# Key stage of a hybrid decoder layer: prior rows sent a second time already turned, key weights split by channel halves, ADA chunks 8 to 15 behind the key stage

## The chip, the cores and the metric

One Trainium2 chip; the kernel is one program that runs on its 8 cores, each with its own block of 128 prompt rows and its own sample sequence. No core talks to another. The metric is the device time of the slowest core in microseconds (us). Three runs of the kernel before gave 439.44, 440.02 and 440.25 us; the median is 440.02 us.

## The reference, cut to what matters

One layer of a decoder, for a prompt of 1024 rows and for 8 sample sequences of 4 rows, all in float32:

```python
def _layer(x, c, conv_prev, C0, n0, m0, w_ada, b_ada, g1n, g2n, w_in, ...):
    mod = (jax.nn.silu(c) @ w_ada + b_ada)[:, None, :]
    sh1, sc1, gt1, sh2, sc2, gt2 = jnp.split(mod, 6, axis=-1)
    h = _rmsnorm(x, g1n) * (1 + sc1) + sh1
    mix, new_conv, C1, n1, m1 = _mixer(h, ...)      # z = h @ w_in, gated conv, mLSTM over all earlier rows, @ w_out
    x = x + gt1 * mix
    h = _rmsnorm(x, g2n) * (1 + sc2) + sh2
    x = x + gt2 * (jnp.square(jax.nn.relu(h @ w_up)) @ w_down)
```

`w_ada` is 1024 x 6144, `w_in` 1024 x 8200, `w_out` 1024 x 1024, `w_up` and `w_down` 1024 x 4096 and back: some 100 MB of weights that every core reads. The mLSTM state that a block of rows needs is a weighted sum over all rows before it, so every core computes the keys and the input and forget gates of up to 7 blocks of prior rows (7 x 128) by itself.

## The kernel before

TensorE is called PE here, VectorE DVE, ScalarE ACT, GpSimd POOL; SP is the queue that issues the loads.

**Order.** One list of events (`schedule()`, L71) is walked by each engine's program, and each engine does the part of an event that it has. An engine works in strict program order; semaphores join the engines. So the list fixes the order on every engine, and the SP queue has a list of loads of its own, `STREAM` (L107), also in strict order. Weights come as chunks of 1 MiB into ten slots (`RAW`, `RAWN = 10`); a chunk is issued when what stood in its slot has been used.

**The first stage** (`ada` 0 to 3). The modulation vector comes out of 24 chunks of `w_ada`, two to a step q of 512 columns: 16 instructions a chunk on PE (L599), a copy of the row by ACT (`AROW`, L924), four transposes (`turned`, L576), and a sum and an addition on DVE (L1160, L1162). Steps 0 and 1 give the scale `sc1`, from which DVE makes the gain `A1` (L1167); steps 2 and 3 give the shift.

**The key stage.** For each prior block j of 128 rows (`XP[:, j]`, 0.5 MiB, channels in the free dimension): ACT squares the rows and takes the root (`xrow`, L941, L942), DVE takes the reciprocal and scales the rows in place (L1184, L1185); PE turns the scaled rows with 8 transposes into two PSUM banks (`xturn`, L576, tile XP); ACT writes the high part of the turned rows times `A1` (`turned_hi`, L951), DVE the low part (`turned_lo`, L1190), both into `XT`, which has two buffers; PE multiplies them with the key weights, which were split into a high and a low part as well (`WKH`, `WKL`), in three products per channel tile, 24 matmuls of 512 columns a block (`kpass`, L674 to L676), and does 16 small gate products (L684, L685). DVE takes the result out (`KP`, L1202). The key weights come as two chunks by heads: chunk K0 has heads 0 and 1 of all channels, K1 has heads 2 and 3. DVE makes the high part of K0 (L1131), ACT that of K1 (L903), DVE both low parts (L1138). Block 0 is done in two halves by heads, with matmuls of 256 columns (L650, L653, L656).

Between the blocks PE does `ada` chunks 4 to 13, the statistics of the own rows (`ownsq`: ACT L912, POOL L541, PE L582), the two key chunks for the own rows (`lin K`, L879), the first gate rows (L632) and a bias (`keybias`, L639).

**After the key stage** come the linear maps of the own rows, 1 MiB and 32 instructions a chunk (L879), with `ada` 14 to 23 between them, the decays (`decaymm`, L697 on), the weighted keys (`kw`), eight products `G` over the prior rows (L719 to L721), and then only own rows to the end.

Of the kernel before, what the change touches and what calls it, by code (L numbers as in the profile page):

```python
# [24 lines left out]
F32 = mybir.dt.float32  # L25
# [27 lines left out]
UNBIASED = 5  # L53
# [17 lines left out]
def schedule():  # L71

    ev = [("silu", 0), ("xrow", 0), ("ada", 0), ("xturn", 0), ("ada", 1), ("ada", 2), ("turned", 0), ("ada", 3), ("turned", 1),
          ("khi", 0), ("xsplit", 0), ("khi", 1), ("klo", 0), ("xrow", 1), ("klo", 1), ("xsplit", 1), ("kpass", 0), ("xrow", 2), ("ownsq", 0),
          ("xsplit", 2), ("xrow", 3), ("kpass", 1), ("ownx", 0), ("ada", 4), ("ada", 5), ("xturn", 3), ("xsplit", 3), ("xrow", 4), ("kpass", 2),
          ("turned", 2), ("ada", 6), ("ada", 7), ("xturn", 4), ("xsplit", 4), ("xrow", 5), ("kpass", 3),
          ("turned", 3), ("ada", 8), ("ada", 9), ("h", 0), ("xturn", 5), ("xsplit", 5), ("xrow", 6), ("kpass", 4),
          ("turned", 4), ("lin", "K", 0), ("firstrows", 0), ("lin", "K", 1), ("xturn", 6), ("keybias", 0),
          ("ada", 10), ("ada", 11), ("xsplit", 6), ("kpass", 5),
          ("turned", 5), ("ada", 12), ("ada", 13), ("kpass", 6), ("turned", 6)]  # L80
    ev += [("gout", 0), ("lin", "Q", 0), ("gates", 0), ("ada", 14), ("ada", 15), ("lin", "Q", 1), ("turned", 7), ("decay", 0),
           ("ada", 16), ("ada", 17), ("decaymm", 0), ("lin", "XC", 0), ("turned", 8)]
# [47 lines left out]
SLOTS = slots()  # L130

# [49 lines left out]
def build():  # L181
# [13 lines left out]
    x_prior_d = din("x_prior", [NPRI, P, D])  # L195
    small_d = din("small", [P, SMALL])
# [59 lines left out]
    RSX = sb("RSX", [P, NPRI])  # L256
    GSS = sb("GSS", [H, 2 * NS])
# [145 lines left out]
    x_rows = [PS[:, 4 + k // 4, (k % 4) * P:(k % 4 + 1) * P] for k in range(KT)]  # L403
# [15 lines left out]
    with es, nc.Block() as block:  # L419

        @block.sync
        def _(sp):
            sp.dma_start(FIXED[:], small_d).then_inc(S("small_in"), 16)
            for ev in STREAM:
                if ev[0] == "rows":
                    sp.dma_start(XP[:, ev[1], :], x_prior_d[ev[1]]).then_inc(xp_in[ev[1]], 16)
                elif ev[0] == "own":
# [16 lines left out]
        def _(pool):  # L444
# [109 lines left out]
            def reload(_):  # L554
# [3 lines left out]
                pool.wait_ge(S("scale_done"), 2)  # L558
# [9 lines left out]
        def _(pe):  # L568
# [15 lines left out]
            def ada(a):  # L584
# [57 lines left out]
            def first_keys():  # L642

                k_out, x = heads(kp_ps[0]), XT[:, 0]
                for g in range(2):
                    pair = slice(2 * g, 2 * g + 2)
                    pe.wait_ge(S("wk_hi0" if g == 0 else "wk_hi1"), 2)
                    for k in range(KT):
                        pe.wait_ge(S("ht_hi"), k + 1)
                        mm(k_out[:, pair], x[:, k, 0, :], WKH[:, pair, k, :], start=k == 0, stop=False)  # L650
                    for k in range(KT):
                        pe.wait_ge(S("ht_lo"), k + 1)
                        mm(k_out[:, pair], x[:, k, 1, :], WKH[:, pair, k, :], start=False, stop=False)  # L653
                    pe.wait_ge(S("wk_lo"), 2 * g + 2)
                    for k in range(KT):
                        mm(k_out[:, pair], x[:, k, 0, :], WKL[:, pair, k, :], start=False, stop=k == KT - 1)  # L656
                    if g == 0:
                        turn_prior(1)

            def kpass(j):  # L660

                k_out, x = kp_ps[j % 2], XT[:, j % 2]
                if j == 0:
                    first_keys()
                else:
                    pe.wait_ge(S("ht_lo"), KT * (j + 1))
                    if j == 6:
                        pe.wait_ge(S("gate_read"), 1)
                    if j == 5:
                        pe.wait_ge(S("bkb_done"), 1)  # L670
                    if j >= 2:
                        pe.wait_ge(S("k_out"), j - 1)
                    for k in range(KT):
                        mm(heads(k_out), x[:, k, 0, :], WKH[:, :, k, :], start=k == 0, stop=False)  # L674
# [850 lines left out]
```

## Time and profile before

| | before |
|---|---|
| median of 3 runs | 440.02 us |
| the profiled execution, its own time | 440.06 us |
| its span (slowest core, core 4) | 438.3 us |
| spans of the 8 cores | 436.2 to 438.3 us |
| mean granted TensorE clock of the cores | 0.982 to 0.990 |
| PE busy | 412.4 us (94%), 3399 instructions |
| DVE busy | 121.3 us (28%) |
| ACT busy | 114.9 us (26%) |
| POOL busy | 52.6 us (12%) |
| DMA | 104.36 MB, mean 238 GB/s |

Busy is the time in which an engine had an instruction at work. The span runs from the first to the last instruction; the profiled execution took 1.8 us more than that. PE is idle for 25.9 us in all, and nearly all of it lies in the first 34 us and in the last 12 us. A granted clock of 1.00 means 2.4 GHz for TensorE, 0.50 means 1.2 GHz.

### The profile page before, as it was taken

What the parts mean: (1) busy time and instruction counts of PE and PEld (TensorE: products, weight loads), DVE (VectorE), ACT (ScalarE), POOL (GpSimd) and SP (SyncE); (2) the same over time, 40 slices, a digit from 0 to 9 for tenths busy, and PEclk for the clock granted to TensorE, in tenths of its full rate; (3) what the DMA queues carried; (4) which work ended last, traced back from release to release, by engine and by line L of the source; (5) the groups of instructions that cost most, each with busy time, mean ns of one, the idle gap of its engine ahead of it and who ended that gap; (6) DMA issues with size and microseconds to landing.
All of it is one profiled execution on the core that took longest, in us unless ns stands there. A gap on an engine that the chain in (4) does not pass through costs nothing.

```text
span 438.3 us, 8734 instructions; the slowest of 8 cores (436.2 to 438.3 us)
## 1 busy us (share of the span) xinstructions
PE 412.4 (94%) x3399; PEld 376.4 (86%) x3399; DVE 121.3 (28%) x343; ACT 114.9 (26%) x295; POOL 52.6 (12%) x68
## 2 busy tenths in 40 slices
PE   0759999999999999999999999999999999999993
PEld 0349778978799788889999989999999999999993
DVE  1064735020377153310500022332122222100002
ACT  3054635021450541201211334013232222000001
POOL 0002000050070000000480310211200000001011
PEclk9978999999999999999999999999999999999999
DMA  8999999797899993333955776889999999994001
GB/s 216 333 323 330 333 342 333 238 281 194 250 327 345 342 348 120 96 97 103 279 158 182 216 230 197 272 211 251 345 309 289 284 285 301 281 295 135 1 1 49
DMA packets 16440, 104.36 MB, mean 238 GB/s; under 512 B 1792, under 2 KB 2832, under 8 KB 4624
## 3 DMA queue, kind: packets, MB, share of 16 engines
q1 hardware_dynamic: 15728, 101.67, 74.7%
q0 software_dynamic: 672, 2.14, 1.8%
q8 instruction: 28, 0.46, 0.4%
q14 instruction: 12, 0.10, 0.1%
HBM read 102.19 MB, written 1.61 MB: 237 GB/s over the span
## 4 chain that ended last, share of the span: by engine, by line
PE 91%; DMA 5%; ACT 1%; SPq 1%; issue 1%; DVE 1%; DVEq 0%; ACTq 0%
PE PS L879 56%; DMA RAW<-w_k 5%; PE PS L599 4%; PE PS L576 4%; PE PS L757 3%; PE PS L719 3%; PE PS L720 3%; PE PS L721 3%; PE PS L674 3%; PE PS L675 3%; PE PS L676 2%; PE PS L685 1%; PE PS L684 1%; SPq L435 1%; PE PS L632 1%
## 5 line engine op out<-in xcount | busy, mean ns | idle before, releaser
L879 PE MATMUL PS<-HF,RAW 128*128 128x134 f32 (+1 forms) x1536 | 179.7, 276 | 0.1
L879 PEld LDWEIGHTS PS<-HF,RAW 128*128 128x128 f32 x1536 | 177.0, 189 | 2.5 <-issue 1.8
L879 PE MATMUL PS<-U,RAW 128*128 128x132 f32 x512 | 57.9, 276 | 0.0
L879 PEld LDWEIGHTS PS<-U,RAW 128*128 128x128 f32 x512 | 57.8, 190 | 0.0
L599 PE MATMUL PS<-RAW,CP 128*32 128x256 f32 x384 | 25.3, 402 | 13.0 <-DMA RAW<-w_ada 13.0
L599 PEld LDWEIGHTS PS<-RAW,CP 128*32 128x32 f32 x384 | 11.6, 113 | 22.2 <-issue 16.4
L1394 DVE SCALAR_TENSOR_TENSOR X<-PS,MOD,X 128x128 f32<-128x128 f32 x16 | 5.6, 352 | 62.3 <-PE PS L879 62.3
L1106 ACT ACTIVATE TMP<-TMP,BI 128x128 f32<-128x128 f32 x32 | 12.6, 394 | 39.0 <-DVE TMP L1419 39.0
L719 PE MATMUL PS<-KHI,XPH 128*128 128x512 f32 x56 | 22.8, 407 | 0.0
L720 PE MATMUL PS<-KLO,XPH 128*128 128x512 f32 x56 | 21.8, 390 | 0.0
L721 PE MATMUL PS<-KHI,XPL 128*128 128x512 f32 x56 | 21.8, 390 | 0.0
L1190 DVE SCALAR_TENSOR_TENSOR XT<-PS,A,XT 128x128 fp32r<-128x128 f32 x56 | 15.2, 344 | 21.0 <-ACT XT L951 20.9
L674 PE MATMUL PS<-WKH,XT 128*128 128x512 f32 x48 | 19.4, 405 | 0.0
L1060 ACT ACTIVATE SQ<-X 128x132 f32<-128x132 f32 x16 | 4.8, 305 | 54.6 <-DVE X L1395 54.6
L675 PE MATMUL PS<-WKH,XT 128*128 128x512 f32 x48 | 18.8, 391 | 0.0
L676 PE MATMUL PS<-WKL,XT 128*128 128x512 f32 x48 | 18.7, 390 | 0.0
L951 ACT ACTIVATE XT<-PS,A 128x128 fp32r<-128x128 f32 x56 | 15.2, 382 | 10.7 <-PE PS L576 8.8
L924 ACT ACTIVATE AROW<-PS 128x512 f32<-128x512 f32 x12 | 7.1, 594 | 37.3 <-PE PS L599 37.2
L520 POOL TENSOR_TENSOR HF<-X,FIXED 128x264 f32<-128x264 f32 x4 | 2.5, 626 | 112.1 <-DVE X L1395 112.1
L879 PE MATMUL PS<-VF,RAW 128*128 128x132 f32 x128 | 14.8, 277 | 0.5 <-DVE VF L1389 0.5
L879 PEld LDWEIGHTS PS<-VF,RAW 128*128 128x128 f32 x128 | 14.5, 190 | 0.7 <-issue 0.7
L1418 DVE COPY BI<-PS 128x4 f32<-128x4 f32 x16 | 2.6, 162 | 43.5 <-PE PS L879 38.9
(278 smaller groups left out, 448.1 us busy)
## 6 DMA issues: line engine op xcount, KB each, us to landing
RAW<-w_ada SPq DMA_DIRECT2D x24, 1024.0 KB, 14.6
RAW<-w_up SPq DMA_DIRECT2D x16, 1024.0 KB, 6.6
RAW<-w_down SPq DMA_DIRECT2D x16, 1024.0 KB, 6.2
RAW<-w_xc SPq DMA_DIRECT2D x4, 1024.0 KB, 7.6
RAW<-w_cg SPq DMA_DIRECT2D x4, 1024.0 KB, 12.4
RAW<-w_bg SPq DMA_DIRECT2D x4, 1024.0 KB, 13.4
RAW<-w_v SPq DMA_DIRECT2D x4, 1024.0 KB, 9.3
RAW<-w_o SPq DMA_DIRECT2D x4, 1024.0 KB, 5.2
```

Of the source, the lines that this page charges most:

```text
L576: return pe.transpose(out, in_, IDENT[0:in_.shape[0], 0:in_.shape[0]])
L599: ins = mm(mod_ps(q)[0][g:g + 32, 256 * (a % 2):256 * (a % 2) + 256].rearrange("p (t n) -> p t n", t=2), CP[:, k, :], RAW[:, slot, :, k, : ...
L674: mm(heads(k_out), x[:, k, 0, :], WKH[:, :, k, :], start=k == 0, stop=False)
L675: mm(heads(k_out), x[:, k, 1, :], WKH[:, :, k, :], start=False, stop=False)
L676: mm(heads(k_out), x[:, k, 0, :], WKL[:, :, k, :], start=False, stop=k == KT - 1)
L719: mm(g_ps(d), xh, KHI[:, j, :], start=j == 0, stop=False)
L720: mm(g_ps(d), xh, KLO[:, j, :], start=False, stop=False)
L721: ins = mm(g_ps(d), xl, KHI[:, j, :], start=False, stop=j == NPRI - 1)
L757: ins = mm(out, G_ALL[:, k, h * DK:(h + 1) * DK], RAW[:, slot, :, k, :], start=k == 0, stop=k == KT - 1)
L879: ins = mm(out[:, t], RAW[:, slot, t, k, :], x(k), start=first and k == 0, stop=last and k == KT - 1)
L951: f(XT[:, j % 2, k, 0, :], x_rows[k], ACT.Copy, scale=A1[:, k, 0:1]).then_inc(S("ht_hi"), 1)
L1190: stt(XT[:, j % 2, k, 1, :], x_rows[k], A1[:, k, 0:1], XT[:, j % 2, k, 0, :].bitcast(F32), ALU.mult, ALU.subtract) \
```

## The change

Every prior block is now loaded twice: as rows (`x_prior`, as before) and as channels by rows (`x_cols`, 0.5 MiB a block, turned on the host side of the input). ACT and DVE build `XT` from the loaded channels in SBUF instead of from PSUM, and they do it on rows that are not yet scaled; the scale of a row (`RSX`) is applied when the key result leaves PSUM (`RSK`, its product with the constant `KSCALE`), and for the gates by two small DVE operations and one small matmul in `gates`. The 56 transposes of prior rows on PE are gone, and `first_keys` with its matmuls of 256 columns.

The key weights come in halves by channel: chunk K0 has channel tiles 0 to 3 of all heads, K1 tiles 4 to 7. ACT makes all high parts (`khi` 0 to 3), DVE all low parts. Blocks 0 and 1 are each done in two halves (`keys`, `xhalf`), the first halves between `ada` 1 and `ada` 2. `A1` is made in halves as well. Blocks 2 to 6 go as before.

`ada` 8 to 15 are moved behind the key stage, and so all later chunks have later places in the list; `STREAM` is ordered anew. The channel buffers are three (`XR`), taken from tiles that are free then; a load of block 3 and later waits until the low part of an earlier block has been made (`ROW_BEFORE`).

PE at the start of the program, before: RAW with CP is a chunk of `w_ada`, FIXED with XP a transpose of prior rows, FIXED with AROW one of the modulation, WKH and WKL the key weights.

```order
L599 MATMUL PS<-RAW,CP 32x256 x7
L576 MATMUL PS<-FIXED,AROW 128x128 [waits arow_done,mod_done]
L576 MATMUL PS<-FIXED,AROW 128x128 x3
L650 MATMUL PS<-WKH,XT 128x256 [waits wk_hi0,ht_hi]
L650 MATMUL PS<-WKH,XT 128x256 [waits ht_hi] x7
L653 MATMUL PS<-WKH,XT 128x256 [waits ht_lo] x8
L656 MATMUL PS<-WKL,XT 128x256 [waits wk_lo]
L656 MATMUL PS<-WKL,XT 128x256 x7
L576 MATMUL PS<-FIXED,XP 128x128 [waits xn_done,ht_lo]
L576 MATMUL PS<-FIXED,XP 128x128 x7
L650 MATMUL PS<-WKH,XT 128x256 [waits wk_hi1,ht_hi]
```

The same place after the change (the rows of the second half of block 0 follow `ada` 3):

```order
L604 MATMUL PS<-FIXED,AROW 128x128 [waits arow_done,small_in]
L604 MATMUL PS<-FIXED,AROW 128x128 x3
L665 MATMUL PS<-WKH,XT 128x512 [waits wk_hi,ht_hi] x4
L668 MATMUL PS<-WKH,XT 128x512 [waits ht_lo] x4
L671 MATMUL PS<-WKL,XT 128x512 [waits wk_lo] x4
```

```order
L671 MATMUL PS<-WKL,XT 128x512 [waits wk_lo] x4
L625 MATMUL PS<-RAW,CP 32x256 [waits raw_in3]
L625 MATMUL PS<-RAW,CP 32x256 x7
L625 MATMUL PS<-RAW,CP 32x256 [waits raw_in4]
L625 MATMUL PS<-RAW,CP 32x256 x7
L604 MATMUL PS<-FIXED,AROW 128x128 [waits arow_done,mod_done]
L604 MATMUL PS<-FIXED,AROW 128x128 x3
L665 MATMUL PS<-WKH,XT 128x512 [waits wk_hi,ht_hi] x4
```

Key products stand ahead of `ada` 2 and 3 now, of half the channels and all four heads, and no transpose of XP is left.

The SP queue, whose order is that of the loads, before:

```order
L423 DMA FIXED<-small 128x851
L426 DMA XP<-x_prior 128x1024
L435 DMA RAW<-w_ada 128x2048 x4
L435 DMA RAW<-w_k 128x2048 x2
L426 DMA XP<-x_prior 128x1024 x2
L428 DMA XO<-x_own 128x8x134
L435 DMA RAW<-w_ada 128x2048 x2
L426 DMA XP<-x_prior 128x1024
L435 DMA RAW<-w_ada 128x2048 x2
```

and after (JUNK, XR and KP are where the three channel buffers lie):

```order
L446 DMA FIXED<-small 128x851
L463 DMA RAW<-w_ada 128x2048 x2
L454 DMA JUNK<-x_cols 128x1024
L463 DMA RAW<-w_k 128x2048
L454 DMA XR<-x_cols 128x1024
L463 DMA RAW<-w_ada 128x2048 x2
L463 DMA RAW<-w_k 128x2048
L454 DMA KP<-x_cols 128x1024
L449 DMA XP<-x_prior 128x1024 x2
L454 DMA JUNK<-x_cols 128x1024 [waits ht_lo]
L463 DMA RAW<-w_ada 128x2048 x2
L456 DMA XO<-x_own 128x8x134
```

K0 has moved ahead of `ada` 2, the rows of blocks 0 and 1 behind K1, and the load of block 3's channels stops the queue until block 0 has been split.

ACT at the place where the row statistics begin, after:

```order
L918 ACTIVATE WKH<-RAW 128x4x256 [waits raw_in5] x2
L967 ACTIVATE XT<-JUNK,A 128x128 [waits xt_in0,scale_done]
L967 ACTIVATE XT<-JUNK,A 128x128 x3
L967 ACTIVATE XT<-XR,A 128x128 [waits xt_in1,scale_done]
L967 ACTIVATE XT<-XR,A 128x128 x3
L956 ACTIVATE PS,SSX<-XP 128x1024 [waits xp_in0,consts_set]
L957 ACTIVATE RSX<-SSX,EPSC 128x1 [waits act_step]
L956 ACTIVATE PS,SSX<-XP 128x1024 [waits xp_in1,consts_set]
L957 ACTIVATE RSX<-SSX,EPSC 128x1 [waits act_step]
L967 ACTIVATE XT<-KP,A 128x128 [waits xt_in2,k_mm]
```

Before, the first pair of statistics (L941, L942) stood right behind SIG at the program's start; now the first root is taken behind the split of blocks 0 and 1 and ahead of that of block 2.

The diff, cut to its core:

```diff
-UNBIASED = 5
+UNBIASED = 6
@@ schedule
-    ev = [("silu", 0), ("xrow", 0), ("ada", 0), ("xturn", 0), ("ada", 1), ("ada", 2), ("turned", 0), ("ada", 3), ("turned", 1),
-          ("khi", 0), ("xsplit", 0), ("khi", 1), ("klo", 0), ("xrow", 1), ("klo", 1), ("xsplit", 1), ("kpass", 0), ("xrow", 2), ("ownsq", 0),
...
+    ev = [("silu", 0), ("ada", 0), ("ada", 1), ("turned", 0), ("xhalf", 0, 0), ("khi", 0), ("klo", 0), ("khi", 1), ("klo", 1), ("xhalf", 1, 0),
+          ("keys", 0, 0), ("gateprod", 0, 0), ("keys", 1, 0), ("ada", 2), ("ada", 3), ("turned", 1),
+          ("khi", 2), ("khi", 3), ("klo", 2), ("xhalf", 0, 1), ("klo", 3), ("xhalf", 1, 1), ("keys", 0, 1), ("gateprod", 0, 1), ("xrow", 0), ("keyout", 0),
+          ("xrow", 1), ("xsplit", 2), ("keys", 1, 1), ("gateprod", 1, 1), ("keyout", 1), ("xsplit", 3), ("kpass", 2), ("ownsq", 0), ("ada", 4), ("ada", 5),
...
+STREAM = WEIGHTS[:2] + [("cols", 0), WEIGHTS[2], ("cols", 1)] + WEIGHTS[3:6] + [("cols", 2), ("rows", 0), ("rows", 1), ("cols", 3)]
+STREAM += WEIGHTS[6:8] + [("own", 0), ("rows", 2), ("cols", 4)] + WEIGHTS[8:10] + [("cols", 5), ("rows", 3), ("rows", 4), ("cols", 6), ("rows", 5), ("rows", 6)]
+STREAM += WEIGHTS[10:]
+ROW_BUFFER = (0, 1, 2, 0, 1, 0, 1)
+ROW_BEFORE = (None, None, None, 0, 1, 3, 4)
@@ sync
+                elif ev[0] == "cols":
+                    buf, last = ROW_BUFFER[ev[1]], ROW_BEFORE[ev[1]]
+                    if last is not None:
+                        sp.wait_ge(S("ht_lo"), split_at(last, KT - 1))
+                    sp.dma_start(XR[buf], x_cols_d[ev[1]]).then_inc(xt_in[buf], 16)
@@ tensor
-            def turn_prior(j):
...
-                for k in range(KT):
-                    ins = turn(x_rows[k], XP[:, j, k * P:(k + 1) * P])
+            def keys(j, q):
+
+                k_out, x = heads(kp_ps[j]), XT[:, j]
+                ks = range(4 * q, 4 * q + 4)
+                for k in ks:
+                    pe.wait_ge(S("wk_hi"), k // 2 + 1)
+                    pe.wait_ge(S("ht_hi"), split_at(j, k))
+                    mm(k_out, x[:, k, 0, :], WKH[:, :, k, :], start=k == 0, stop=False)
+                for k in ks:
+                    pe.wait_ge(S("ht_lo"), split_at(j, k))
+                    mm(k_out, x[:, k, 1, :], WKH[:, :, k, :], start=False, stop=False)
+                for k in ks:
+                    pe.wait_ge(S("wk_lo"), k // 2 + 1)
+                    mm(k_out, x[:, k, 0, :], WKL[:, :, k, :], start=False, stop=k == KT - 1)
@@ scalar
+                f(WKH[:, :, 2 * n:2 * n + 2, :], raw_key(n // 2)[:, :, 2 * (n % 2):2 * (n % 2) + 2, :], ACT.Copy).then_inc(S("wk_hi"), 1)
-                own.link(f(JUNK[:], XP[:, j, :], ACT.Square, accum_out=SSX[:, j:j + 1]))
+                own.link(f(square_ps, XP[:, j, :], ACT.Square, accum_out=SSX[:, j:j + 1]))
-                for k in range(KT):
-                    f(XT[:, j % 2, k, 0, :], x_rows[k], ACT.Copy, scale=A1[:, k, 0:1]).then_inc(S("ht_hi"), 1)
+                for k in ks:
+                    f(XT[:, j % 2, k, 0, :], XR[buf][:, k], ACT.Copy, scale=A1[:, k, 0:1]).then_inc(S("ht_hi"), 1)
@@ vector
+                    half = slice(4 * (q % 2), 4 * (q % 2) + 4)
+                    stt(out[:, half], MOD[:, m:m + 4, :], 1.0, bc(gain[:, half], 2), ALU.add, ALU.mult).then_inc(S("scale_done"), 1)
+                own.link(ts(RSK[:, j:j + 1], RSX[:, j:j + 1], KSCALE, None, ALU.mult))
-                    ts(KP[:, j, :], k_out, KSCALE, None, ALU.mult).then_inc(S("k_out"), 1)
+                    ts(KP[:, j, :], k_out, RSK[:, j:j + 1], None, ALU.mult).then_inc(S("k_out"), 1)
+                own.link(tt(GP[:, 0:NPRI], GP[:, 0:NPRI], bc(RSX[:], 2 * H), ALU.mult))
+                tt(GP[:, 0:NPRI], GP[:, 0:NPRI], rep(pbr_ps, NPRI), ALU.add).then_inc(S("gp_done"), 1)
```

## Rows read from the trace of the kernel before

**Rows 1.** The page, the span in 40 equal slices of 10.96 us, PE.

```profile
PE   0759999999999999999999999999999999999993
```

**Rows 2.** Busy time by stretch: length, PE, PEld, DVE, ACT, POOL, clock, DMA share, GB/s.

```profile
27.40:50.10 22.70, 20.70 (x153) 17.96 (x152) 14.18 (x31) 12.29 (x30) 2.88 (x3) 0.79 1.00 332
50.10:105.80 55.70, 55.68 (x475) 45.39 (x474) 17.72 (x58) 17.77 (x52) 6.89 (x7) 1.00 0.92 293
105.80:142.00 36.20, 36.10 (x358) 32.16 (x357) 20.18 (x52) 12.54 (x23) 8.63 (x7) 1.00 0.90 287
142.00:400.00 258.00, 257.50 (x2054) 243.20 (x2053) 58.65 (x167) 61.96 (x165) 29.53 (x38) 1.00 0.79 240
```

**Rows 3.** The chain of waits, key stage: start us, us, what.

```profile
5.05 22.25 DMA RAW<-w_k
...
32.59 1.94 PE PS L576 x8
...
47.22 1.86 PE PS L599 x32
49.08 1.02 PE PS L576 x8
...
59.89 0.24 PE PS L674
...
66.35 0.44 PE PS L576 x4
...
133.59 3.65 PE PS L879 x32
```

**Rows 4.** Busy time by stretch of 2 us, as Rows 2: the clock.

```profile
34.00:36.00 2.00, 2.00 (x11) 2.00 (x10) 0.74 (x2) 1.38 (x6) 0.00 (x0) 0.50 1.07 336
...
38.00:40.00 2.00, 2.00 (x24) 1.90 (x24) 0.37 (x2) 1.21 (x2) 0.64 (x1) 1.00 0.97 336
```

**Rows 5.** Timeline of ACT and DVE: start, us, what, idle before.

```profile
7.99 1.28 ACT L942 ACT_TABLE_LOAD   x1
9.28 0.29 ACT L942 ACTIVATE RSX<-SSX,EPSC 128x1 f32<-128x1 f32 x1
24.07 2.17 ACT L951 ACTIVATE XT<-PS,A 128x128 fp32r<-128x128 f32 x8 [1.91 <-DVE A L1167]
25.33 2.16 DVE L1190 SCALAR_TENSOR_TENSOR XT<-PS,A,XT 128x128 fp32r<-128x128 f32 x8
27.38 2.00 ACT L903 ACTIVATE WKH<-RAW 128x1024 fp32r<-128x1024 f32 x2 [1.14 <-DMA RAW<-w_k]
27.40 2.35 DVE L1138 TENSOR_TENSOR WKL<-RAW,WKH 128x1024 fp32r<-128x1024 f32 x2
29.30 1.04 ACT L941 ACTIVATE JUNK<-XP 128x1024 f32<-128x1024 f32 x1
31.58 0.75 DVE L1185 TENSOR_SCALAR XP<-XP,RSX 128x1024 f32<-128x1024 f32 x1 [0.51 <-DVE RSX L1184]
39.66 0.69 DVE L1202 TENSOR_SCALAR KP<-PS 128x512 f32<-128x512 f32 x1 [1.63 <-PE PS L685]
```

**Rows 6.** Groups of ACT instructions by form: busy us, mean ns, idle before.

```profile
L951 ACT ACTIVATE XT<-PS,A 128x128 fp32r<-128x128 f32 x56 | 15.2, 382 | 10.7 <-PE PS L576 8.8 <-DVE A L1167 1.9
L1072 ACT ACTIVATE HF<-X,A 128x128 f32<-128x128 f32 x8 | 3.2, 402 | 9.8 <-DVE X L1395 9.8
```

**Rows 7.** The loads by line: KB each, us to landing.

```profile
FIXED<-small SPq DMA_DIRECT2D x1, 425.5 KB, 3.4
```

**Rows 8.** Timeline, statistics of the own rows on ACT and POOL.

```profile
38.12 1.09 ACT L912 ACTIVATE HF<-XO 128x1072 f32<-128x1072 f32 x1
39.36 3.16 POOL L541 TENSOR_TENSOR HF<-HF 128x536 f32<-128x536 f32 x3 [38.03 <-ACT HF L912]
```

**Rows 9.** Timeline of DVE and PE ahead of the decays.

```profile
115.53 1.76 DVE L1220 TENSOR_TENSOR PT<-PT,LF 128x4 f32<-128x4 f32 x7
118.32 0.41 PE L697 MATMUL PS<-PT,ONESR 128*128 128x32 f32 x2
```

More of the change, by code:

```diff
@@ L373, in raw_at, with raw_key @@
         return SLOTS[ev][0:2]
+    def raw_key(half):
+        return RAW[:, raw_at(("lin", "K", half))[0]].rearrange("p t k n -> p (t k) n").rearrange("p (h k) n -> p h k n", h=H)
     def freed(ev):
@@ new lines, in gate_products, with gateprod @@
+            def gate_products(j, ks):
+                gate, x = gate_ps[:, j * P:(j + 1) * P], XT[:, j % 2]
+                for k in ks:
+                    mm(gate, WGS[:, k].rearrange("p x n -> p (x n)"), x[:, k, 0, :], start=k == 0, stop=False)
+                    ins = mm(gate[0:2 * H], WGS[:, k, 0, :], x[:, k, 1, :], start=False, stop=k == KT - 1)
+                return ins
+            def gateprod(j, q):
+                pe.wait_ge(S("wgs_done"), 1)
+                ins = gate_products(j, range(0 if j else 4 * q, 4 * q + 4))
+                if q:
+                    ins.then_inc(S("k_mm"), 1)
@@ L660, in kpass @@
             def kpass(j):
                 k_out, x = kp_ps[j % 2], XT[:, j % 2]
[L663 to L674, printed above, removed]
-                        mm(heads(k_out), x[:, k, 1, :], WKH[:, :, k, :], start=False, stop=False)
-                        mm(heads(k_out), x[:, k, 0, :], WKL[:, :, k, :], start=False, stop=k == KT - 1)
-                        if j == 1 and k == 3:
-                            turn_prior(2)
@@ L690, in gates @@
+                mm(pbr_ps, ONES[0:2 * H, :], DG[:], start=True, stop=True)
                 for t in range(8):
@@ L843, in lin @@
                 o = out_no(kind, j)
-                pe.wait_ge(raw_in[slot], landed)
-                if (kind, i) == ("Q", 1):
-                    pe.wait_ge(S("mod_done"), 7)
+                if kind == "K":
+                    for half in range(2):
+                        s, value = raw_at(("lin", "K", half))
+                        pe.wait_ge(raw_in[s], value)
+                else:
+                    pe.wait_ge(raw_in[slot], landed)
                 if (kind, i) == ("K", 1):
-                    pe.wait_ge(S("mod_done"), 5)
+                    pe.wait_ge(S("mod_done"), 4)
                 if first and o >= BANKS:
@@ L878, in lin @@
                             pe.wait_ge(S("u_f32"), 4 * i + k // 2 + 1)
-                        ins = mm(out[:, t], RAW[:, slot, t, k, :], x(k), start=first and k == 0, stop=last and k == KT - 1)
+                        w = raw_key(k // 4)[:, 2 * i + t, k % 4, :] if kind == "K" else RAW[:, slot, t, k, :]
+                        ins = mm(out[:, t], w, x(k), start=first and k == 0, stop=last and k == KT - 1)
                     if t == 0 and last and kind in ("OUT", "DOWN"):
@@ L915, in ownx @@
                 act.wait_ge(S("ss_own"), 1)
[L916 removed]
+                f(RSB, PS[:, 1, 0:NH], ACT.Sqrt, bias=EPSC[:, 0:1], scale=1.0 / D).then_inc(S("rs_own"), 1)
             def ada(a):
@@ L1502 @@
             x_prior=arr(prior.reshape(NPRI, P, D)),
+            x_cols=arr(prior.reshape(NPRI, P, KT, P).transpose(0, 3, 2, 1)),
             small=small,
```

191 lines of the change are left out of this document (86 added, 105 removed).

## The prediction, made before the changed kernel was run

> **What bounds the kernel now.** I read the slices of the page first: PE is below nine tenths only in the first three slices and the last one [rows 1]. The busy time by stretch says it more sharply: from 50.1 us on PE is busy for 55.68 of 55.70 us, 36.10 of 36.20 and 257.50 of 258.00 [rows 2]. So behind 50 us the time is PE's own work, and a microsecond comes off in two ways alone: less work for PE there, or reaching the same work sooner. The tail (the last 12 us) isn't touched. In the head the chain of waits stands on the load of the key weights until 27.3 us, then goes over the row statistics of block 1 to the transposes at 32.6 us, and from there it is PE without a break [rows 3]. In the 22.7 us between the landing of K1 and block 2's first product PE does 20.7 us of work [rows 2], part of it at half speed: its clock is 0.50 at 34 to 36 us and 1.00 again at 38 [rows 4]. The loads run at 332 GB/s here [rows 2]: the head is bound by bytes, then by a slow and crowded PE.
>
> I measure the change by T, the start of block 2's product. Before it is 50.10 us, the end of the transposes that begin at 49.08 [rows 3].
>
> **The landing of K1.** In the old order K1 ends 7.25 MB into the stream (small 0.44, rows 0 0.52, four ADA and two key chunks of 1.05) and lands at 27.30 us [rows 3]. In the new one it ends at 7.78 MB: rows 0 went behind, two channel blocks came ahead. 0.53 MB at 332 GB/s [rows 2] is 1.6 us: K1 lands at 28.9. The same sum gives K0 at 17.8, the second channel block at 19.4 and ADA 3 at 25.7. So the first halves of blocks 0 and 1 (24 matmuls and 8 gate products, 24 x 0.23 + 0.5 = 6.1 us, at 0.23 a piece [rows 3]) fit between 19 and 26 us, where PE was half idle, and cost nothing; if the cover failed they would cost up to 6.1.
>
> **From K1 to T.** ACT's two quarters of the high part take 1.0 us each, four channel tiles of XT 1.1 us (2.17 for eight), DVE's quarter of the low part 1.2 (2.35 for two), four low tiles 1.1 [rows 5].
> - ACT: high parts until 30.9, XT of block 0 until 32.0, of block 1 until 33.1.
> - DVE: low part 2 until 31.1, XT block 0 until 33.1, low part 3 until 34.3, XT block 1 until 35.4.
> - PE: block 0's last four products wait for low part 3 at 34.3. At half clock they take 4 x 0.46 = 1.9, the gates 0.9: 37.1. Block 1 needs 12 products and 16 gates. If the clock comes back at 38, as far behind the start of dense work as before [rows 4], this is 2 at 0.46, 10 at 0.23 and 1.0 of gates: 41.4.
> - ACT goes on with the statistics of block 0 and 1. One is a square of 1.04 us, the read of its sum and a root, some 1.5 us from 29.30 to 30.8. The table load of 1.28 us, which stood in empty time at 7.99, now comes here, as the first root does [rows 5]: 33.1 + 1.5 + 1.3 = 35.9, then 37.4, then XT of block 2 until 39.6. DVE: rows 0 from 35.9 (reciprocal, the new product, 0.75 of scaling, 1.1 in all) until 37.0, the result of block 0 0.69, rows 1 until 38.8, XT of block 2, 2.2, until 41.0.
>
> Both paths end at 41.0 to 41.4. I take T = 41.4: 8.7 us sooner.
>
> The Trainium skill (ScalarE: Activation LUTs, What ACT_TABLE_LOAD costs) puts a drain of about 1.38 us beside the 1.28 us of a load, 2.66 in all. By that the statistics path would end at 42.4 and the forecast be 1.0 us higher, an estimate from its figure. The trace shows the root starting at 9.28, at the load's end, so I leave it at 1.3.
>
> **The source of XT moves from PSUM to SBUF.** The nearest rows of ACT are 382 ns a piece from PSUM and 402 from SBUF, both 128 x 128 with a pointer scale [rows 6]. So 8 x 0.02 = 0.2 us a block at most, and I take 0: ACT needs 3.7 us a block and DVE 4.0, beside 6.46 of PE (59.89 to 66.35 [rows 3]).
>
> **PE's work behind T.** The transposes of blocks 4 to 6 go: 1.02 [rows 3] twice, and 0.9 for the one taken between own matmuls, 2.9 us. ADA 4 and 5 were ahead of T and are now behind it: +1.86 [rows 3]. The own rows' sum likewise: +0.3. The small matmul in the gates: +0.1. ADA 8 to 15 are only moved: behind T either way, 0. Sum -0.6. The transposes of blocks 0 to 3 and the matmuls of 256 columns are in T already.
>
> **New waits.** (1) The SP queue stops at block 3's channels until block 0 is split, 33.1 us. Behind it stand ADA 4 and 5, the own rows, rows 2 and everything else. What was issued ahead of it, up to 9.35 MB, has landed at 28.9 + 1.57/0.332 = 33.6. A load of 0.44 MB takes 3.4 us from issue to landing with an empty queue [rows 7], so block 3's lands at some 36.9 and not at 35.2: the stream is 1.7 us late from there. (2) The own rows (12.52 MB) then land at 44.9; square 1.1, POOL 3.2 [rows 8]: 49.3. PE comes for them at T + 6.46 + 1.86 = 49.7. That is a margin of 0.4 us; without it kpass 3 waits. Bounds 0 and 2, I take 0.2. (3) ADA 7 (15.66 MB) lands at 54.3 and is wanted at 57.9: covered. (4) Block 4's XT needs ADA 5's row, rows 2 and the own root first on ACT, but kpass 3 runs for 6.46 us above it: covered. (5) Two DVE operations more before the gates' tanh, 0.4 to 0.6 us: the last of that chain ended at 117.29 and PE came at 118.32 [rows 9], so they fit in 1.0.
>
> **The stream behind the key stage.** PE gets to `lin Q` some 16 us sooner, since ADA 8 to 13 no longer come ahead. XC3, the 12th chunk behind the rows, is at 31.4 MB and lands at 28.9 + 23.6/0.332 + 1.7 = 101.7; PE wants it at about 117, 16 us earlier than the 133.59 of before [rows 3]. Freed slots come early enough too, since each is one of ten. In the G stage six more ADA chunks come, under eight products of 5.6 us.
>
> **Sum.** 438.3 - 8.7 - 0.6 + 0.2 = 429.2 of span, and the 1.8 us around it: 431.0 against the profiled execution's 440.06, which is the median's 440.02 within 0.01%.
>
> **Rivals.**
> - A, the forecast: 431.0, own range 429.3 to 432.9. Chance 0.60.
> - B, the clock stays at 1.2 GHz past 42 us. For it: PE is idle from ADA's last transposes at 28 us to 31, and then waits for quarters instead of running dense as it did from 32.6. Against: the first halves give it work between 19 and 26. Price: 12 products at 0.46 instead of 2 of them, +2.3, 16 gates at 0.12, +1.0, and one or two more microseconds in block 2: 434 to 436. Chance 0.15.
> - C, the stream is later than summed. The rate falls to 293 GB/s, which the next stretch shows [rows 2] (there because slots were full, which speaks against it), or the empty queue costs more. The own rows land at 46.8 or later, PE waits 1.5 to 3 for its sum: 432.5 to 434. Chance 0.10.
> - D, better than summed: T nearer 40 because the clock never falls and the table load hides; 429.5 or less. Chance 0.08.
> - E, slower than before: with 3.67 MB more to load and ADA moved to where PE already takes 1 MiB in 3.7 us, the stream falls behind between `lin Q` and XC3. PE reaches XC3 16 us after it lands; to lose these and the 9 gained it would have to land 25 us late, at 126: a mean rate below 23.6 MB / 95 us = 248 GB/s, where the rows show 332 for a full queue. From that rate down it decides; at 240 GB/s XC3 comes at 129, and the time is about 442. Chance 0.03.
> - F, the change doesn't do what it says: the first halves don't get done before ADA 2 and pile up behind K1, up to +6.1: 437. Chance 0.04.
>
> **How the numbers follow.** The forecast is A's. The range takes in A, C, most of B and D: 428.6 to 435.6; it leaves out the worst of B, E and F. Within 0.2% of before is 439.1 to 440.9, about what a measurement of this kernel can tell from no change: only a sum of B, C and F gets there, 0.02. Slower, E and unknown mishaps: 0.04. Faster: 0.94.
>
> **What would show it.** In the profile after: K1's use by ACT at 28.9; key products between 19 and 26 us; the table load at 34 behind the square of block 0; block 2's product at 41.4; no row of PE for a transpose of prior rows; PE's busy time lower by 7 to 10 us; the product for the own rows waiting for POOL by less than 1 us; PE without idle time from T to 425 us. I am wrong if PE waits for a weight chunk behind T, if T is beyond 44, or if PE's idle time between T and the tail exceeds 1.5 us.

## The result, and the profile after

The changed kernel takes 442.44 us (median) against 439.93 us of the kernel before beside it. The ratio is 1.0053 with a 95% interval of 1.0037 to 1.0069: slower, where 431.0 us and faster were predicted. Some executions are disturbed on one die or both and come out much longer (one of the five here, at 459.11 us); the ratios and the medians of the table below leave them out, by which this median is 442.34 us.

The first thing to read is the span of each core, after:

```profile
core 0: 434.4 us, clock 0.992
core 1: 441.0 us, clock 0.992
core 2: 434.5 us, clock 0.991
core 3: 437.7 us, clock 0.988
core 4: 439.5 us, clock 0.988
core 5: 435.1 us, clock 0.991
core 6: 434.4 us, clock 0.991
core 7: 439.2 us, clock 0.993
```

Before, all eight lay within 436.2 to 438.3 us. Now four are faster than any was, and three are slower than the slowest was. The metric takes the slowest, so the question is what core 1 has that core 0 lacks. Its slices of the page answer [rows 1]:

```profile
PE   0497779999999999999999999999999999999993
...
DMA  7993999997999963745735664699988888883001
GB/s 206 333 311 113 284 329 316 347 334 231 318 343 341 369 252 153 286 175 209 280 151 192 227 210 187 216 275 305 315 282 299 288 288 288 291 288 117 0 1 50
```

The fourth slice (33 to 44 us) moves 113 GB/s: the loads have stopped. And PE reaches nine tenths three slices later than before. Stretches of core 1, columns as in [rows 2]:

```profile
30.00:34.00 4.00, 2.90 (x38) 1.36 (x36) 0.00 (x0) 1.54 (x3) 0.00 (x0) 1.00 0.51 187
34.00:38.00 4.00, 2.50 (x9) 1.68 (x10) 3.35 (x9) 3.99 (x11) 0.00 (x0) 1.00 0.00 0
38.00:42.00 4.00, 3.80 (x23) 2.84 (x22) 3.22 (x9) 3.82 (x9) 0.00 (x0) 1.00 0.50 163
58.00:62.00 4.00, 4.00 (x13) 3.15 (x13) 3.54 (x7) 2.70 (x9) 0.00 (x0) 0.57 0.99 325
```

From 34 to 38 us not a byte moves. The SP queue shows why (start us, us to issue):

```profile
6.88 3.69 SPq L449 DMA_DIRECT2D XP<-x_prior  x2
37.56 0.33 SPq L454 DMA_DIRECT2D JUNK<-x_cols  x1
37.93 0.91 SPq L463 DMA_DIRECT2D RAW<-w_ada  x2
38.88 1.84 SPq L456 DMA_DIRECT2D XO<-x_own  x1
```

The stop at block 3's channels ends at 37.56 and the own rows are issued at 38.88. ACT, POOL and PE of core 1 then hand the delay on (start us, us, what, idle before):

```profile
53.23 1.10 ACT L927 ACTIVATE HF<-XO 128x1072 f32<-128x1072 f32 x1 [6.98 <-DMA XO<-x_own]
```

```profile
54.48 2.82 POOL L569 TENSOR_TENSOR HF<-HF 128x536 f32<-128x536 f32 x3 [53.15 <-ACT HF L927]
```

```profile
57.76 0.54 PE L610 MATMUL PS<-HF,ONESR 128*128 128x134 f32 x2 [3.50 <-POOL HF L569]
57.99 0.73 PE L695 MATMUL PS<-WKH,XT 128*128 128x512 f32 x1
58.52 0.63 PE L696 MATMUL PS<-WKH,XT 128*128 128x512 f32 x1
```

Before, ACT had these rows at 38.12 [rows 8]; now they come at 53.23, and PE stands still for 3.50 us. Behind the wait its clock falls: the starts of L695 and L696 lie 0.43 to 0.53 us apart where 0.23 is usual, and the granted clock of 58 to 62 us is 0.57. Eight matmuls run like that, which is another 1.6 us. On core 0 the own rows are there at 48.35, and the wait is 0.4 us. Over the cores (0 to 7) the wait for POOL is 0.4, 3.5, 0, 2.4, 3.4, 1.4, 0 and 3.0 us (cores 2 and 6 wait 1.0 and 0.8 us at this place for ACT's copy of a row, L939); every core with 2.4 or more has the half clock behind it and a span of 437.7 or more, every other one is at 434.4 to 435.1.

That leaves the cores without the long wait still 5 to 6 us above the forecast span of 429.2. PE of core 1 in the head:

```profile
21.35 2.14 PE L665 MATMUL PS<-WKH,XT 128*128 128x512 f32 x4 [3.48 <-ACT WKH L918]
23.28 1.91 PE L668 MATMUL PS<-WKH,XT 128*128 128x512 f32 x4
24.99 1.91 PE L671 MATMUL PS<-WKL,XT 128*128 128x512 f32 x4
...
27.45 1.14 PE L665 MATMUL PS<-WKH,XT 128*128 128x512 f32 x4
...
30.34 1.93 PE L625 MATMUL PS<-RAW,CP 128*32 128x256 f32 x32
33.31 0.63 PE L604 MATMUL PS<-FIXED,AROW 128*128 128x128 f32 x4 [1.03 <-ACT AROW L939]
...
45.72 0.47 PE L695 MATMUL PS<-WKH,XT 128*128 128x512 f32 x1 [2.00 <-DVE XT L1203]
```

The first halves start at 21.35. Block 0's runs at half speed, 1.7 to 1.9 us from group to group of four, 0.43 a matmul; block 1's, from 27.45 on, runs at 0.23. Block 1's half ends at 30.34, and only then come `ada` 2 and 3. Block 2's first product (T of the prediction) is at 45.72 here and at 43.5 to 44.8 on the other cores, not at 41.4. ACT of core 1:

```profile
32.46 0.60 ACT L939 ACTIVATE AROW<-PS 128x512 f32<-128x512 f32 x1 [9.24 <-PE PS L625]
32.95 1.99 ACT L918 ACTIVATE WKH<-RAW 128x1024 fp32r<-128x1024 f32 x2
...
38.52 1.28 ACT L957 ACT_TABLE_LOAD   x1
39.82 0.29 ACT L957 ACTIVATE RSX<-SSX,EPSC 128x1 f32<-128x1 f32 x1
...
41.45 2.44 ACT L967 ACTIVATE XT<-KP,A 128x128 fp32r<-128x128 f32 x8
```

ACT starts on K1 at 32.95. It wasn't waiting for the load (e3_key10_late below has ACT start on K1 at 28.05 to 30.14 over the cores): ahead of K1's high part in its program stands the copy of `ada` 3's row (L939), and that waited 9.24 us for PE.

The start of the first halves is late too, at 21.35 and not 19. Ahead of K0's high part ACT splits block 0's channels, and it had to wait for the gain `A1`, which DVE makes out of `ada` 1's row:

```profile
18.87 1.28 ACT L967 ACTIVATE XT<-JUNK,A 128x128 fp32r<-128x128 f32 x4 [2.35 <-DVE A L1178]
20.06 1.99 ACT L918 ACTIVATE WKH<-RAW 128x1024 fp32r<-128x1024 f32 x2
```

### The profile page after: what moved, and what is told of

It is laid out like the page before. It is cut to its first block, busy times and chain, and to the rows that moved or that the text cites. A ratio compares the mean times of both kernels' runs of the same rounds, so it can differ in the third digit from the quotient of the medians.

```text
span 441.0 us, 8636 instructions; the slowest of 8 cores (434.4 to 441.0 us)
## 1 busy us (share of the span) xinstructions
PE 407.4 (92%) x3321; PEld 368.3 (84%) x3321; DVE 122.3 (28%) x353; ACT 118.3 (27%) x297; POOL 53.9 (12%) x69
## 4 chain that ended last, share of the span: by engine, by line
PE 84%; DMA 6%; ACT 2%; issue 2%; POOL 2%; DVE 2%; SPq 0%; DVEq 0%; POOLq 0%; ACTq 0%
PE PS L897 53%; PE PS L625 4%; DMA XO<-x_own 3%; PE PS L733 3%; PE PS L771 3%; PE PS L735 3%; PE PS L734 3%; DMA RAW<-w_ada 3%; PE PS L604 2%; PE PS L695 2%; PE PS L696 2%; PE PS L697 2%; POOL KP L501 2%; PE PS L665 1%; ACT WKH L918 1%
## 5 line engine op out<-in xcount | busy, mean ns | idle before, releaser
L625 PE MATMUL PS<-RAW,CP 128*32 128x256 f32 x384 | 25.1, 403 | 11.9 <-DMA RAW<-w_ada 11.9
L1127 ACT ACTIVATE TMP<-TMP,BI 128x128 f32<-128x128 f32 x32 | 12.6, 394 | 39.1 <-DVE TMP L1438 39.1
L939 ACT ACTIVATE AROW<-PS 128x512 f32<-128x512 f32 x12 | 7.1, 594 | 50.7 <-PE PS L625 50.6
L695 PE MATMUL PS<-WKH,XT 128*128 128x512 f32 x40 | 16.7, 418 | 2.0 <-DVE XT L1203 2.0
L696 PE MATMUL PS<-WKH,XT 128*128 128x512 f32 x40 | 16.3, 407 | 0.0
L697 PE MATMUL PS<-WKL,XT 128*128 128x512 f32 x40 | 16.1, 403 | 0.0
L771 PE MATMUL PS<-RAW,G_ALL 128*128 128x256 f32 x64 | 14.5, 379 | 0.0
L733 PEld LDWEIGHTS PS<-KHI,XPH 128*128 128x128 f32 x56 | 10.5, 188 | 4.2 <-issue 2.3
```

The lines of the kernel that those rows point to most:

```text
L625: ins = mm(mod_ps(q)[0][g:g + 32, 256 * (a % 2):256 * (a % 2) + 256].rearrange("p (t n) -> p t n", t=2), CP[:, k, :], RAW[:, slot, :, k, : ...
L696: mm(heads(k_out), x[:, k, 1, :], WKH[:, :, k, :], start=False, stop=False)
L697: mm(heads(k_out), x[:, k, 0, :], WKL[:, :, k, :], start=False, stop=k == KT - 1)
L733: mm(g_ps(d), xh, KHI[:, j, :], start=j == 0, stop=False)
L771: ins = mm(out, G_ALL[:, k, h * DK:(h + 1) * DK], RAW[:, slot, :, k, :], start=k == 0, stop=k == KT - 1)
L1127: f(y[:, 0:L], y[:, 0:L], ACT.Relu, bias=BI[:, i % 2, t, 0:1])
```

## The experiments

Each is a small edit of the changed kernel. The table has them all: T (block 2's first product) and the wait of L610 for POOL over the cores, the spans of the profiled run, the median of the undisturbed runs, and the ratio to before with its 95% interval.

```
kernel          T            POOL wait  spans          median  ratio
after           43.5 - 45.7  0   - 3.5  434.4 - 441.0  442.34  1.0053 (1.0037 - 1.0069)
e1_own_early    43.5 - 45.2  0          433.1 - 435.0  436.48  0.9929 (0.9909 - 0.9948)
e2_cols_late    43.4 - 45.4  0          433.1 - 435.5  437.08  0.9942 (0.9922 - 0.9961)
e3_key10_late   40.7 - 42.8  0   - 3.3  431.0 - 437.6  438.51  0.9972 (0.9952 - 0.9992)
e4_ownx_late    43.4 - 44.8  0          433.8 - 435.5  437.80  0.9955 (0.9938 - 0.9972)
w1_warm         41.8 - 43.6  1.4 - 3.5  433.6 - 436.8  439.45  0.9980 (0.9962 - 0.9998)
w2_root         42.8 - 44.6  1.2 - 3.8  434.1 - 440.0  441.56  1.0042 (1.0028 - 1.0055)
c1_combo        41.3 - 42.8  0          432.0 - 435.1  436.66  0.9920 (0.9901 - 0.9939)
c2_root         40.7 - 42.0  0          431.8 - 433.1  434.28  0.9872 (0.9855 - 0.9889)
c3_all          40.8 - 42.7  0          431.6 - 433.6  434.56  0.9871 (0.9854 - 0.9888)
d1_bias_late    40.4 - 42.3  0          431.0 - 432.7  433.87  0.9862 (0.9846 - 0.9878)
```

**The own rows' load ahead of the queue's stop (e1_own_early).**

```diff
-... + [("cols", 2), ("rows", 0), ("rows", 1), ("cols", 3)]
-STREAM += WEIGHTS[6:8] + [("own", 0), ("rows", 2), ("cols", 4)]
+... + [("cols", 2), ("rows", 0), ("rows", 1), ("own", 0), ("cols", 3)]
+STREAM += WEIGHTS[6:8] + [("rows", 2), ("cols", 4)]
```

> The load of the own rows stands ahead of the load at which the SP queue stops (block 3's channels), all else as after the change. Theory Q (the stop empties the queue for some 8 us, so the own rows land at 48 to 53 us, PE waits for their statistics and then runs at half clock): the wait of the own product (L610) is gone on all eight cores, spans draw together at 434 to 435.5 us, time 436 to 437, ratio to before 0.991 to 0.993. Theory B (it is the 3.67 MB more that make the stream late, in whatever order): the time stays above 440, since what stood behind is later by as much.

Moving one load of 0.55 MB takes 5.9 us off the median. No core waits for POOL, and T is where it was. So the late own rows, with the half clock behind the wait, are the slowest core's excess over the others, and without them the change is faster than before.

**The stop behind `ada` 4 and 5 and the own rows (e2_cols_late):** block 3's channels still wait for block 0's split, but 2.6 MB more stand ahead of them.

```diff
+... + [("cols", 2), ("rows", 0), ("rows", 1)]
+STREAM += WEIGHTS[6:8] + [("own", 0), ("cols", 3), ("rows", 2), ("cols", 4)]
```

> The stopping load stands behind ADA 4, ADA 5 and the own rows, so the queue has 2.6 MB more to work on while it waits. Theory Q: no stretch without loads between 30 and 40 us, own rows in time, spans 433 to 435.5, time 435 to 437; if the gap costs anything beside the own rows, it is faster than the run with the own rows alone moved by 1 us or more. Theory B: above 440.

The gap is gone, as core 1 shows, columns as above:

```profile
34.00:38.00 4.00, 3.27 (x11) 2.04 (x12) 3.69 (x8) 3.92 (x11) 0.00 (x0) 1.00 0.99 329
```

The time stays that of e1_own_early, whose interval overlaps. So the 8 us of empty or half-empty queue show no cost beyond the own rows: what else stood behind the stop had slack.

**Block 1's first half behind `ada` 2 and 3 (e3_key10_late).**

```diff
-("keys", 0, 0), ("gateprod", 0, 0), ("keys", 1, 0), ("ada", 2), ("ada", 3), ("turned", 1),
+("keys", 0, 0), ("gateprod", 0, 0), ("ada", 2), ("ada", 3), ("turned", 1), ("keys", 1, 0),
```

> Block 1's first half is moved from ahead of ADA 2 and 3 to behind their transposes on PE. Theory P (the first halves run at half clock until 30 us and hold up ADA 2 and 3, whose operands had landed at 26): ADA 3 ends 3 us sooner, the queue's stop ends 2 to 3 us sooner, block 2's product starts 1 to 3 us sooner, and the time falls by 2 to 3 us to 439 to 440.5; the spread of the cores stays at some 6 us. If the landings and not PE set this place: within 0.5 us of 442.4.

PE and then ACT of its core 0:

```profile
20.11 2.14 PE L665 MATMUL PS<-WKH,XT 128*128 128x512 f32 x4 [3.49 <-ACT WKH L918]
...
25.09 1.93 PE L625 MATMUL PS<-RAW,CP 128*32 128x256 f32 x32
```

```profile
28.32 2.01 ACT L918 ACTIVATE WKH<-RAW 128x1024 fp32r<-128x1024 f32 x2 [0.52 <-DMA RAW<-w_k]
```

Now `ada` 2 and 3 run at 25.09, and ACT's wait for K1 is a wait for the load, which ends at 28.32: so the landing forecast at 28.9 was right. T comes 1.8 to 4.1 us sooner, 2.7 in the middle of the cores, and lies at 40.7 to 42.8, around the forecast 41.4. The median gains more than that, 3.8 us: the queue's stop ends sooner as well, and of the waits for POOL one long one is left in the profiled run (core 1, 3.3 us, with a span of 437.6, while core 0 is down to 431.0). A new cost shows: all eight cores now wait 1.9 to 2.4 us before T, and on six of them the clock falls behind that wait.

**The own rows' product behind kpass 3 (e4_ownx_late)**, where `ownx` moves past `kpass` 3 on PE and its load stays late.

> The product for the own rows stands behind block 3 on PE and behind block 4's split on ACT and DVE; the loads are as late as after the change. Theory Q in the part 'PE's wait and the half clock behind it are the cost': the wait is gone although the own rows still land at 48 to 53 us, spans 433.5 to 436, time 436 to 438. If the late stream costs by itself (ADA chunks, channels of block 4 and 5), other waits come in its place and the time stays above 440.

A later place in PE's program does nearly as much as an earlier load: 437.80 us for 436.48, and no wait for POOL. A wait of 0.6 us of L604 for ACT's work on the own rows (L931) is part of the difference.

**Matmuls of ones that keep PE busy in the head (w1_warm)**: 43 small matmuls, whose result nothing uses, ahead of `ada` 0, `ada` 1 and the first halves.

> The kernel after the change with 43 matmuls of ones into an unused bank on PE in its idle time before 21 us (they compute nothing that is used), all else the same. Theory H (the first halves cost because they run at 0.43 us a matmul): the 12 products of block 0's first half take 2.8 us and not 5.6, the first halves end at 26 to 27 us instead of 30, block 2's product starts 2 to 3 us sooner, the time falls to 439 to 440. If the clock falls back in the gap before 21 us, nothing changes, and the time is 442.

PE of core 0 (lines are shifted: L676, L679, L682 are the key products):

```profile
20.88 1.09 PE L679 MATMUL PS<-WKH,XT 128*128 128x512 f32 x4
21.80 1.09 PE L682 MATMUL PS<-WKL,XT 128*128 128x512 f32 x4
...
26.10 1.93 PE L634 MATMUL PS<-RAW,CP 128*32 128x256 f32 x32
```

Four key products take 0.9 instead of 1.7 to 1.9 us, `ada` 2 starts at 26.10, and T comes 0.2 to 3.8 us sooner, 2 in the middle of the cores. So the half speed of block 0's first half was PE's clock, and not the new source of XT or the loads. The waits for POOL stay, 1.4 to 3.5 us on all eight cores, and the median gains 2.9 us.

**The root's table loaded early (w2_root)**: a square root of a constant on ACT right behind the splitting of the gate weights.

```diff
+                act.wait_ge(S("consts_set"), 1)
+                f(ROOT[:, 0:1], EPSC[:, 0:1], ACT.Sqrt)
```

> The changed kernel with nothing but an early square root of a constant on ACT, so that the root's table load stands in empty time; own rows, key_10 and ownx stay where the change put them. Theory L (the table load alone is 1.3 us on the path to T, and what it gives beyond that in c2_root over c1_combo, 2.7 us, is the TensorE clock that no longer falls after a shorter wait): T comes 1.0 to 1.5 us sooner on each core, the wait for XT shrinks from 1.0 to 2.0 us to under 1, but the wait for POOL's sum of the own rows grows by as much on the cores that have one, since their landing doesn't move: slowest core about 440 to 441, cores that don't wait 432 to 433.5, median of the runs 440 to 441.5. Rival M (the load is hidden by the late own rows anyway or by another wait of ACT): T the same within 0.3 on each core, median 442.4.

It isn't clear-cut on T alone, as T differs between cores by when ACT gets to K1 (it comes from 2.3 us sooner to 0.4 later). From ACT's start on K1 to T it is: 12.7 to 12.8 us on all eight cores after, 12.1 to 12.5 here. So the table load was on the path with 0.3 to 0.65 of its 1.28 us. DVE takes over: the prediction had it free 0.5 us ahead of the root (35.4 and 35.9), and on core 1 after it had been idle for 0.56 us when the root came. The waits for POOL stay, and the median (441.56) is 0.8 lower: both theories missed something, as the load is neither hidden nor worth 1.3.

**Put together (c1_combo)**: own rows and `ada` 4 and 5 ahead of the stop, `ownx` behind kpass 3, block 1's first half behind `ada` 3.

> Three edits together: the own rows and ADA 4, 5 are issued ahead of the load at which the SP queue stops, the own product stands behind block 3, and block 1's first half behind ADA 2 and 3. If the two causes found are separate and add up (own rows 5.6 us, first halves 2 to 3 us): block 2's product starts at 41 to 43 us, no wait for POOL on any core, spans 430.5 to 432.5, time 433 to 434.5, ratio 0.984 to 0.988. If the first halves' delay is hidden by something else once the own rows are in time: no better than 436.8.

It misses its expectation by 2 to 3 us, where the two gains were simply added. The POOL wait is gone and T is at 41.3 to 42.8, yet four cores have spans of 433.8 to 435.1 and the other four of 432.0 to 432.2. Core 0 is one of the first; the stretch of 44 to 48 us and PE:

```profile
44.00:48.00 4.00, 4.00 (x12) 3.12 (x11) 2.28 (x8) 3.45 (x9) 0.18 (x1) 0.57 0.99 349
```

```profile
42.79 0.47 PE L695 MATMUL PS<-WKH,XT 128*128 128x512 f32 x1 [2.00 <-DVE XT L1203]
...
44.70 0.63 PE L696 MATMUL PS<-WKH,XT 128*128 128x512 f32 x1
45.13 0.63 PE L697 MATMUL PS<-WKL,XT 128*128 128x512 f32 x1
```

All eight cores wait 2.0 to 2.2 us before T. On four the clock falls 0.5 to 1.5 us after it, on four it doesn't. From T to the span's end the first four take 392.3 to 392.5 us and the others 390.6 to 390.7, so the fallen clock costs 1.7 us; the rest of the difference between their spans is in T.

**The same with the early root (c2_root).**

> The three edits, and ACT takes one root of a constant right behind the sigmoid, so that the table load of 1.28 us falls into empty time and not between the statistics of block 0. If the path over ACT's statistics sets the start of block 2's product (PE shows 2.0 us of idle time there, released by DVE): 1.0 to 1.4 us faster than the same kernel without it. If PE's own work sets it: no difference.

Core 0, the same stretch:

```profile
44.00:48.00 4.00, 4.00 (x29) 3.32 (x29) 2.28 (x8) 3.45 (x9) 0.38 (x1) 1.00 1.04 334
```

The wait is 1.3 to 1.4 us on all cores, and the clock falls on none (29 matmuls in the stretch, where c1_combo had 12). The median is 434.28, 2.4 us less than c1_combo. From ACT's start on K1 to T it is 12.0 to 12.1 us for 12.6 to 12.9, so the path gives 0.65; with the 1.7 us that the four cores with the fallen clock lost, this is the whole of the 2.4. This version beats both kernels.

**And with the matmuls of ones as well (c3_all).**

> All of it: three edits, early root, and the matmuls of ones. With the queue, the order and the table load mended, little is left for the clock, since ADA 2 and 3 only wait for their landing at 26 us: 0 to 1 us faster than without the matmuls of ones, 431.5 to 433.5. If theory H is wrong, the same or slower.

434.56, as c2_root. Once block 1's half stands behind `ada` 3, a faster first half reaches nothing sooner, as K1's landing decides.

**The key bias behind kpass 6 (d1_bias_late)**, on top of c2_root.

```diff
-("lin", "K", 1), ("xrow", 6), ("keybias", 0), ("kpass", 6), ("keyout", 6)]
+("lin", "K", 1), ("xrow", 6), ("kpass", 6), ("keybias", 0), ("keyout", 6)]
```

> c2_root with the key bias product (keybias) behind kpass 6 instead of right behind the second chunk of lin K. Theory W (about 0.8 us of the work behind T that the forecast didn't have is TensorE waiting for ACT's exit of lin K 1, a wait that the moved ADA 8 to 13 and the transposes covered before): the wait of L655 for KF L1118 goes (0.7 to 0.8 us on each core in c2_root) and the median is 433.3 to 433.9 against 434.28. Rival X (PE only shifts the wait: POOL's additions of the bias and the gates come later and PE waits for them ahead of the decays, or for DVE's exit of block 6): the wait reappears under another row, and the median stays within 0.3 of 434.3.

The wait that goes, in c2_root on core 1 (us in total, times, longest):

```profile
PE PS L655 <- ACT KF L1118: 0.7, 1, 0.7
```

From T to the span's end each of the eight cores takes 0.5 to 0.9 us less than in c2_root (core 1: 390.6 for 391.1). On all eight a smaller wait comes up further on, which c2_root does not have (core 1 of this run):

```profile
100.12 0.63 PE L604 MATMUL PS<-FIXED,AROW 128*128 128x128 f32 x4 [0.44 <-ACT AROW L941]
```

So theory W holds with that much taken off, as rival X had it in kind. The median of 433.87 is the lowest here, but its interval overlaps c2_root's.

## Why the prediction was wrong, point by point

The slowest core's span was to be 429.2 and is 441.0. On core 1 these 11.8 us are: 4.3 of T (45.72 for 41.4), 3.3 of the wait for POOL beyond the 0.2 forecast, 1.6 of half clock behind it, and 2.6, the remainder, in the work behind T. Two of the prediction's own signs of being wrong show there: T is beyond 44, and PE waits 4.9 us between T and the tail where 1.5 was the bound.

**"The landing of K1" was right, the cover of the first halves was not.** K1 lands at 28.3 on core 0 of e3_key10_late, for 28.9. The step that failed is the claim that the first halves "cost nothing". I put them between 19 and 26 us at 0.23 a matmul, from a row of dense work [rows 3]. On core 1 they ended at 30.34, 5.2 us behind the 25.1 that a start at 19 and the 6.1 us give. Of these 2.35 are the start at 21.35: I had left out ACT's split of block 0 and its wait for the gain, both ahead of K0's high part. Nearly all of the other 2.9 is block 0's half at 0.43 a matmul. My own row for PE at half clock was at hand, the 0.50 of [rows 4], and it was used for later products only. And I priced a failure as PE time (rival F, 6.1). The real path is longer: PE's late `ada` 3, ACT's copy of its row, and behind that copy, in program order, ACT's high part of K1. Rival F had the place, but not this mechanism; e3_key10_late gives back 2.7 us of it and w1_warm 2 in the middle of the cores.

**"From K1 to T" was right in size:** 12.5 us forecast from ACT's start on K1, 12.7 to 12.8 measured on all cores, with PE's clock down between 32 and 40 us on six of them and not on cores 1 and 7: ACT and DVE set it there, not PE. The table load fell where I put it. The root starts at 39.82, where the load ends (38.52 + 1.28), so the drain of some 1.38 us that the Trainium skill adds to a load (ScalarE: Activation LUTs, What ACT_TABLE_LOAD costs) isn't seen here either. But a wait was priced by its length alone, and e3_key10_late and c1_combo show that a wait of 2 us before T can bring the clock down behind it, for 1.7 us more.

**The source of XT:** I took 0 and had a bound of 0.2 a block; ACT takes 2.44 us for eight tiles from SBUF and took 2.17 from PSUM [rows 5], so 0.27 a block. No PE wait for it shows behind T.

**New wait (1), the stop of the SP queue, failed, and with it (2).** I let the stop end at 33.1 us, "until block 0 is split", and the stream be 1.7 us late. But that release is made by DVE behind K1, so each microsecond of the first error went into it: it ended at 37.56 on core 1 and 35.3 to 37.6 over the cores. Own rows that were forecast at 44.9 landed at 48.4 to 53.2. Of the 8.3 us on core 1, 4.5 are the late release; the other 3.9 are that the 3.17 MB from there (the channels, two chunks, the own rows) took 15.7 us and not 11.8. Core 1, columns as in [rows 2]:

```profile
37.56:53.23 15.67, 13.47 (x103) 10.54 (x104) 9.67 (x29) 8.52 (x23) 0.00 (x0) 1.00 0.82 246
```

That is 3.85 MB, so some 0.7 MB of it belonged to loads issued behind the own rows, which are in flight with them; the rest of the excess is the slow restart of the empty queue (163 GB/s from 38 to 42 us). No run separates the two. The margin of (2), 0.4 us, was smaller than the error of any term ahead of it. Rival C had the wait and its price (1.5 to 3 us), from a lower rate or a costlier empty queue; it did not have the late release, it stood beside a forecast whose other terms held, and it left out the clock.

**"PE's work behind T" was off by 2.6.** I summed busy time and got -0.6. By place: 0.75 is PE waiting for ACT's exit of `lin K` 1. In the kernel before, block 6's transposes stood between it and the key bias, and now nothing does. d1_bias_late takes this wait out and gets 0.5 to 0.9 back. For the rest I have readings only. From the first chunk of `lin Q` to that of `lin CG` after takes 31.6 us (100.14 to 131.77) for 31.1 before, with the same number of `ada` chunks, 0.2 of it a new wait for DVE (chunks 8 to 13 are the ones that crossed the key stage; 14 and 15 stood behind it already). From there to the long run of own matmuls it is 7.65 us more, where six chunks at 0.93 and three sets of transposes at 0.44 are 6.9. The first product of 512 columns behind an `ada` chunk takes 0.34 us instead of 0.23, and there are three more such places. This part isn't settled by an experiment.

**What held:** no wait for a weight chunk behind T, the stream behind the key stage (rival E), `ada` 7 and block 4 covered, the tanh chain ahead of the decays. The stretch of own work behind the key stage on core 1:

```profile
131.80:400.00 268.20, 267.70 (x2176) 249.56 (x2177) 62.30 (x179) 63.72 (x168) 29.52 (x38) 1.00 0.74 258
```

PE is busy for 267.70 of 268.20 us. Rival B (the clock stays low past 42) didn't happen in its form; the clock fell later, behind waits.

**And one thing was in no step:** the sum was made for one core. With a margin of 0.4 us, eight cores draw eight landings and the slowest counts. Had all been like cores 0 and 6 (434.4, and the 1.5 us around the span), the metric would have fallen by some 0.9%, an estimate.

## What to carry to other kernels

When a load is made to wait in a strict queue, list what stands behind it and shift every landing by the release's own uncertainty; a load with a small margin belongs ahead of the stop. When work is put into a gap of an in-order engine, ask first at what clock it runs there and which copy on another engine stands behind its successor. Ask the same of its start: what stands ahead of its operands on the engine that makes them. And a margin must hold on the worst core, with a wait priced as its length and the matmuls at half clock behind it.

## What the runs showed of the hardware

- Half clock behind a wait of PE, over the eight cores of the profiled run of the changed kernel and of all ten experiments, waits behind 38 us: each of the 14 waits of 2.4 to 3.8 us had the clock fall to one half around its end, from 0.5 us before to 1.3 us behind (1.6 us lost on core 1 after); of the 26 waits of 1.9 to 2.2 us 10 had (four of eight in c1_combo, six of the eight cores of e3_key10_late with the one of 2.4 us among them); of the 64 waits of 0.9 to 1.6 us none.
- In the first halves the count of slow products differs between the cores of one run: after, all 12 of block 0's first half stand 0.41 to 0.56 us apart on cores 0, 1, 4 and 7, while on the others full speed (0.23) comes behind 7 to 9 of them. The Trainium skill (TensorE: Matmul & The Clock Gate, Part 1) says that the count of slow matmuls at a kernel's start varies between runs of one kernel; the differences between the cores here are of that kind.
- The granted clock of a stretch reads 1.00 for the first 27 us of core 1 while its matmuls of 21 to 27 us are 0.43 apart, as at half clock: for this stretch the column can't be trusted, the spacing of the rows can.
- Behind the queue's stop the own rows landed 14.3 us after their issue on core 1 (38.88 to 53.23), and 11.3 on core 0 (37.09 to 48.35).
